# A decoder layer on one core: the convolution of the first merge tile is computed during attention, the key split moves into the compression stage, loads and waits are regrouped

### What is the reference?

```python
h = rmsnorm(x, attn_norm_g)
z = h @ w_in                          # q, keys/values, branch gates, GLU input, merge gates
attn = nsa(q, kc, vc, k_sel, v_sel, k_win, v_win, nsa_gates, slopes)
y_a = attn @ w_attn_out
# conformer_conv: GLU, then a causal depthwise convolution of 31 taps over 512 channels,
# LayerNorm, swish and a projection
u = a * sigmoid(g)
c = conv31(pad(u, 30), conv_w) + conv_b
y_c = silu(layernorm(c)) @ w_conv_out
mg = sigmoid(z[..., OFF_MERGE:] + merge_b)
x = x + (mg[..., :1024] * y_a + mg[..., 1024:] * y_c) @ w_out
# then the mixture of experts and the gated per-layer embedding
```

### What was edited?

- The constants stage issues only the first piece of the projection weights. The other four are issued in `project`, behind the loads of the first rows of x and of the gains. The zeros around the GLU output are stored near the end of `project`, from another zero area, in three stores.
- The block that splits the keys is gone; its four ScalarE copies and two VectorE subtractions are done in `compress`, as soon as the key rows are complete.
- TensorE no longer waits for GpSimd's four memsets at the start of attention; ScalarE waits for two of them ahead of tile 0 and for the others ahead of tile 1.
- The taps and the convolution input of tile 0 are loaded and transposed in `attend`, and the 124 VectorE operations of that tile's convolution are issued one at a time, one for every second score job from the 16th on. The input of tile 1 is loaded there too. The store of zeros to the expert output is done in four pieces with rows a quarter as long.
- In `merge` the convolution of tile j+1 is cut into six parts instead of four, and the addition of the gate bias moves behind the product that feeds the transposes. ScalarE's copy of the transposed rows moves ahead of the sigmoid, and TensorE waits for it only ahead of the second output product. Tile 0 takes the same order of work as the others. The router weights are loaded through SyncE's queue.

The diff, cut to its core (`...` marks what is left out):

```diff
             c = Chain(dve, s_dve)
-            nc.vector.memset(zrow[:, :, :], 0.0).then_inc(s_zero, 1)
...
         @block.sync
         def _(sp):
 
-            w_view = K.w_in[0].rearrange("(k p) n -> p k n", p=P)
-            for n, (o, m) in enumerate(CHUNKS):
-                sp.dma_start(K.w_proj[:, :, o:o + m], w_view[:, :, o:o + m]).then_inc(K.s_w[n], 16)
-
-            sp.wait_ge(s_zero, 1)
-            zt = K.zT_d.rearrange("(c p) t -> p c t", p=P)
-            sp.dma_start(zt[:, :, 0:HALO], zrow[:, :, 0:HALO]).then_inc(s_pad, 16)
-            sp.dma_start(zt[:, :, HALO + SEQ:ZT_COLS], zrow[:, :, :]).then_inc(s_pad, 16)
-            sp.wait_ge(s_pad, 32)
+            load_projection(sp, K, 0)
+
+
+def load_projection(eng, K, n):
+
+    o, m = CHUNKS[n]
+    eng.dma_start(K.w_proj[:, :, o:o + m],
+                  K.w_in[0].rearrange("(k p) n -> p k n", p=P)[:, :, o:o + m]).then_inc(K.s_w[n], 16)
...
+            for n in range(1, len(CHUNKS)):
+                load_projection(sp, K, n)
...
@@ -277,7 +276,13 @@
                 sp.dma_start(zT_view[:, :, ds(HALO + j * P, P)], zT[:, :, :]).then_inc(s_zst, 16)
             sp.sem_inc(s_zst, 16)
             tiles(sp, Chain(sp, c_none[0]), step)
+            zeros = K.vwin[:, 0:NCH, :, 0:HD]
+            sp.dma_start(zT_view[:, :, 0:HALO], zeros[:, :, 0, 0:HALO]).then_inc(s_pad, 16)
+            for g in range(NKV):
+                o = HALO + SEQ + g * HD
+                sp.dma_start(zT_view[:, :, o:o + HD], zeros[:, :, g, :]).then_inc(s_pad, 16)
             store_z(NT - 1)
+            sp.wait_ge(s_pad, 48)
...
@@ -541,6 +547,13 @@
                     posT = T[0:HD, a * CMP_BLOCK + half:(a + 1) * CMP_BLOCK]
                     nc.scalar.copy(kv2[half * HD:half * HD + HD, a, :, SEQ:SEQ + n],
                                    posT.unsqueeze(1).to_broadcast([HD, NKV, n])).then_inc(s_kv[a], 1)
+            act.wait_ge(s_rows, 1)
+            act.wait_ge(s_blocks, 1)
+            for g in range(NKV):
+                nc.scalar.copy(K.keyB[:, g, :], K.kselT[:, g, :]).then_inc(s_high, 1)
+            act.wait_ge(s_high, 2)
+            for g in range(NKV):
+                nc.scalar.copy(K.keyA[0:HD, g, :], K.keyB[0:HD, g, :].bitcast(F32)).then_inc(s_split, 1)
             for a in range(2):
                 act.wait_ge(s_h, a + 1)
                 nc.scalar.copy(bias[:, a:a + 1], H[2 * a][:, NC + 1:NC + 2]).then_inc(s_bs, 1)
...
-            key_rows(sel, sel, pick[HD:96, 0:1], 1)
+            key_rows(sel, sel, pick[HD:96, 0:1], 1).then_inc(s_rows, 1)
             dve.wait_ge(s_pos, 2)
             key_rows(K.kcT[HD:96, :, :], K.kcT[HD:96, :, :], pick[HD:96, 0:1], 2)
+            nc.vector.memset(K.zero_row[:, :], 0.0)
+            for g in range(NKV):
+                dve.wait_ge(s_high, g + 1)
+                nc.vector.tensor_tensor(K.keyA[HD:P, g, :], K.kselT[0:HD, g, :],
+                                        K.keyB[0:HD, g, :].bitcast(F32), ALU.subtract).then_inc(s_split, 1)
...
+            pool.sem_inc(s_blocks, 1)
...
-def split_keys(nc, K):
...
+    seq = first(0) + norms(0) + probs(0) + [("blocks", 0), ("taps", 0)] + window(0)
...
@@ -839,11 +836,22 @@
                     filled(sp, ("Q", t - 2, 1))
                     sp.wait_ge(s_aug, t - 1)
                 sp.dma_start(qrow[t % 2][:, :, :].rearrange("p h n -> p (h n)"), K.q_d[tile_at(t)]).then_inc(s_q[t % 2], 16)
+                if t == 0:
+                    sp.dma_start(oT[0:CW, :, :].rearrange("p k t -> p (k t)"), K.conv_w[0]).then_inc(s_tap, 16)
+                    sp.dma_start(op[0:NCH, 0:2, :].rearrange("p h n -> p (h n)"),
+                                 K.conv_b[0].rearrange("(c p) -> c p", p=P)).then_inc(s_tap, 16)
+                    sp.dma_start(K.conv_in[:, :, :], zT_view[:, :, 0:HALO + P]).then_inc(s_zin, 16)
+                if t == NT - 1:
+                    sp.wait_ge(s_conv, 1)
+                    sp.dma_start(K.conv_in[:, :, :], zT_view[:, :, P:HALO + 2 * P]).then_inc(s_zin, 16)
                 if t == 2:
                     load_merge_weights(sp, K, 0)
-                    sp.dma_start(K.y_d[NE * P:, :].rearrange("(b p) n -> p b n", p=P),
-                                 K.zero_row[:, :].unsqueeze(1).to_broadcast([P, MAX_BLK - NE, D])).then_inc(K.s_zero, 16)
-            sp.wait_ge(K.s_zero, 16)
+                    zeros = K.zero_row[:, :].unsqueeze(1).to_broadcast([P, MAX_BLK - NE, D // 4])
+                    for n in range(4):
+                        sp.dma_start(K.y_d[NE * P:, ts(n, D // 4)].rearrange("(b p) n -> p b n", p=P),
+                                     zeros).then_inc(K.s_zero, 16)
+            sp.wait_ge(K.s_zero, 64)
+            sp.wait_ge(s_zin, 32)
...
+                elif kind == "taps":
+                    pe.wait_ge(s_tap, 32)
+                    for k in range(NCH):
+                        nc.tensor.transpose(b[:, k, 0:CW], oT[0:CW, k, :], K.ident[0:CW, 0:CW])
+                    last = nc.tensor.transpose(b[:, 0, HD:HD + NCH], op[0:NCH, 0:2, :].rearrange("p h n -> p (h n)"),
+                                               K.ident[0:NCH, 0:NCH])
...
-            pe.wait_ge(s_z, 4)
...
@@ -1023,8 +1037,8 @@
                     filled(act, st)
                 if kind == "Q":
                     g = st[2]
-                    if t == 0 and g == 0:
-                        act.wait_ge(s_z, 4)
+                    if t < 2 and g == 0:
+                        act.wait_ge(s_z, 2 * t + 2)
...
+                elif kind == "taps":
+                    nc.scalar.copy(K.cwT[:, :, :], b[:, :, 0:CW])
+                    last = nc.scalar.copy(K.cbT[:, :], b[:, 0, HD:HD + NCH])
...
+            def convolve(n):
+
+                tap, k = divmod(n, NCH)
+                if n == 0:
+                    read(dve, ("taps", 0))
+                    dve.wait_ge(s_zin, 16)
+                c.sync(NCH - 1)
+                src, acc = K.conv_in[:, k, tap:tap + P], K.conv_acc[:, k, :]
+                if tap == 0:
+                    ins = nc.vector.tensor_scalar(acc, src, K.cwT[:, k, 0:1], K.cbT[:, k:k + 1], ALU.mult, ALU.add)
+                else:
+                    ins = nc.vector.scalar_tensor_tensor(acc, src, K.cwT[:, k, tap:tap + 1], acc,
+                                                         ALU.mult, ALU.add)
+                c.mark(ins)
+                if n == NCH * CW - 1:
+                    c.sync()
+                    dve.sem_inc(s_conv, 1)
+
             for st in order:
                 kind, t = st[:2]
-                if kind == "C":
+                if kind == "S":
+                    n = exp_of[st] - CONV_FROM
+                    if n >= 0 and n % 2 == 0 and n // 2 < NCH * CW:
+                        convolve(n // 2)
+                elif kind == "C":
...
         X = [ps(f"X{i}", [P, HALF]) for i in range(2)]
         T = [ps(f"T{i}", [P, 4, P]) for i in range(2)]
...
         @block.sync
         def _(sp):
-            sp.dma_start(zin[:, :, :], zT_view[:, :, 0:HALO + P]).then_inc(s_zl, 16)
+            sp.sem_inc(s_zl, 32)
...
                 if isinstance(j, int) and j == 0:
                     load_merge_weights(sp, K, 1)
+                    sp.dma_start(wr[:, :, 0:NG],
+                                 K.w_router_group[0].rearrange("(k p) n -> p k n", p=P)).then_inc(s_wo, 16)
+                    sp.dma_start(wr[:, :, NG:NL],
+                                 K.w_router_expert[0].rearrange("(k p) n -> p k n", p=P)).then_inc(s_wo, 16)
...
-                sp.wait_ge(s_cv, j + 1)
-                sp.dma_start(zin[:, :, :], zT_view[:, :, ds((j + 1) * P, HALO + P)]).then_inc(s_zl, 16)
+                    sp.wait_ge(s_cv, j + 1)
+                    sp.dma_start(zin[:, :, :], zT_view[:, :, ds((j + 1) * P, HALO + P)]).then_inc(s_zl, 16)
...
         @block.scalar
         def _(act):
-            act.dma_start(h2[0:CW, 0:CONV], K.conv_w[0]).then_inc(s_cl, 16)
...
-            act.wait_ge(s_ct, 1)
-            nc.scalar.copy(cwT[:, :, :], T[0][:, :, 0:CW])
-            nc.scalar.copy(cbT[:, :], T[0][:, 0, 64:64 + NCH]).then_inc(s_cte, 1)
-            act.dma_start(wr[:, :, 0:NG], K.w_router_group[0].rearrange("(k p) n -> p k n", p=P)).then_inc(s_wo, 16)
...
@@ -1291,9 +1325,9 @@
                 if now:
                     act.wait_ge(s_lx, j + 1)
                     nc.scalar.activation(lg[:, :], ln[:, :], ACT.Sigmoid).then_inc(s_sg, 1)
-                    sigmoids(j, 0)
                     act.wait_ge(s_tc, j + 1)
                     nc.scalar.copy(cT[:, :, :], T[0][:, :, :]).then_inc(s_cT, 1)
+                    sigmoids(j, 0)
                 if lag1:
                     for n in range(2):
...
         @block.tensor
         def _(pe):
-            pe.wait_ge(s_cl, 32)
-            for k in range(NCH):
-                nc.tensor.transpose(T[0][:, k, 0:CW], h2[0:CW, ts(k, P)], K.ident[0:CW, 0:CW])
-            nc.tensor.transpose(T[0][:, 0, 64:64 + NCH], h2[0:NCH, CONV:CONV + P], K.ident[0:NCH, 0:NCH])\
```

(75 more changed lines are left out.)

### What did one profiled run look like?

How to read it: one execution, slowest core, us unless ns; L and a number is a source line. 1 busy time by engine, 2 the same in 40 slices (tenths; PEclk the granted TensorE clock), 3 DMA queues, 4 the chain that set the end, 5 groups by cost and what they waited for, 6 DMA issues and landing times. The chain is left out here.

```text
span 4126.1 us, 46225 instructions
## 1 busy us (share of the span) xinstructions
PE 3805.1 (92%) x16522; PEld 2297.6 (56%) x16523; DVE 1666.0 (40%) x4259; ACT 921.2 (22%) x1784; POOL 422.6 (10%) x594
## 2 busy tenths in 40 slices
PE   6999987999999993899999999859999999998999
PEld 3555554555555551344444444448888888886444
DVE  1111115455556565776776776540001001001444
ACT  1111114444445551010110110101111111111332
POOL 1111123111112120000000000000000000000121
PEclk9999997999999996999999999869999999999999
DMA  3111115000000004011111111148735557665332
GB/s 138 49 46 53 47 37 214 6 11 6 11 6 11 11 11 169 19 45 52 34 44 50 33 47 37 50 177 324 277 142 202 217 201 266 227 249 225 114 114 97
DMA packets 171690, 419.80 MB, mean 102 GB/s; under 512 B 11701, under 2 KB 32185, under 8 KB 171608
## 3 DMA queue, kind: packets, MB, share of 16 engines
q1 hardware_dynamic: 138608, 309.87, 21.2%
q10 hardware_dynamic: 20200, 62.61, 3.9%
q0 software_dynamic: 12800, 46.27, 3.2%
HBM read 330.71 MB, written 88.01 MB: 101 GB/s over the span
## 5 line engine op out<-in xcount | busy, mean ns | idle before, releaser
L1450 DVE SCALAR_TENSOR_TENSOR d_conv_acc<-d_conv_in,d_conv_tapsT,d_conv_acc 128x128 f32<-128x128 f32 x2040 | 540.9, 344 | 0.0
L459 PE MATMUL a_Z<-w_proj,a_hT 128*128 128x512 f32 (+1 forms) x1280 | 505.4, 556 | 0.7 <-ACT a_hT L336 0.7
L1353 PE MATMUL d_G<-w_merge,d_hT 128*128 128x512 f32 x1024 | 448.6, 596 | 1.4 <-DMA d_hT<-hT_d 1.4
L459 PEld LDWEIGHTS a_Z<-w_proj,a_hT 128*128 128x128 f32 x1280 | 242.5, 190 | 253.0 <-issue 238.0
L1778 PEld LDWEIGHTS e_GT<-e_xT,w_gate 128*128 128x128 f32 x3008 | 344.5, 193 | 23.3 <-issue 23.3
L1778 PE MATMUL e_GT<-e_xT,w_gate 128*128 128x128 f32 x3008 | 344.9, 276 | 0.9 <-DVE e_xT L1822 0.9
L1783 PE MATMUL e_UT<-e_xT,w_up 128*128 128x128 f32 x3008 | 343.6, 275 | 0.0
L1783 PEld LDWEIGHTS e_UT<-e_xT,w_up 128*128 128x128 f32 x3008 | 339.7, 192 | 0.0
L1793 PE MATMUL e_Y<-w_down,e_hT 128*128 128x512 f32 x752 | 335.3, 599 | 0.0
L1353 PEld LDWEIGHTS d_G<-w_merge,d_hT 128*128 128x128 f32 x1024 | 193.7, 192 | 233.8 <-issue 232.4
L1059 ACT ACTIVATE b_pT_ring<-b_X 128x512 f32<-128x512 f32 x412 | 243.0, 598 | 243.3 <-PE b_X L980 200.5
(11 more groups left out here) (346 smaller groups left out, 4386.4 us busy)
## 6 DMA issues: line engine op xcount, KB each, us to landing
w_gate<-in_w_exp_gate SPq DMA_DIRECT2D x32, 2048.0 KB, 11.3
w_up<-in_w_exp_up SPq DMA_DIRECT2D x32, 2048.0 KB, 16.3
w_down<-in_w_exp_down SPq DMA_DIRECT2D x32, 2048.0 KB, 22.0
y_d<-e_y_rows ACTq DMA_DIRECT2D x47, 512.0 KB, 9.0
y_d<-zero_row SPq DMA_DIRECT2D x1, 16384.0 KB, 53.4
w_proj<-in_w_in SPq DMA_DIRECT2D x4, 2048.0 KB, 14.9
a_x_rows<-in_x SPq DMA_DIRECT2D x16, 512.0 KB
hT_d<-a_hT SPq DMA_DIRECT2D x16, 512.0 KB, 2.6
```

What stands on the lines that cost most here:

```text
L459: last = nc.tensor.matmul(Z[n][:, 0:m], hT[:, k, :], w[:, k, o:o + m], start=(k == 0), stop=(k == KD - 1))
L1353: last = nc.tensor.matmul(G[b][:, :], hT[:, k, :], K.wm[half][:, k, ts(b, HALF)], start=(k == 0), stop=(k == KD - 1))
L1450: ins = nc.vector.scalar_tensor_tensor(acc[:, k, :], src, cwT[:, k, t:t + 1], acc[:, k, :], ALU.mult, ALU.add)
```

### What were the times without the change?

| | before |
|---|---|
| median of 3 runs | 4129.35 us (4127.38 to 4130.25) |
| the profiled execution, its own time | 4127.68 us |
| its span | 4126.1 us |
| TensorE (PE) busy | 3805.1 us, 92% |
| TensorE weight loads (PEld), overlapping | 2297.6 us, 56% |
| VectorE (DVE) busy | 1666.0 us, 40% |
| ScalarE (ACT) busy | 921.2 us, 22% |
| GpSimd (POOL) busy | 422.6 us, 10% |
| mean granted TensorE clock, share of full speed | 0.965 |

### What did the forecast say?

The prediction took TensorE, busy 92% of the span, to bound the kernel, with gains mostly at the seams between stages. Its terms, 24 + 8 + 38 + 30 - 4 = 96 us, gave 4033 us, between 4012 and 4068.

### Faster or slower?

The kernel now needs 3.3% less time.

| | before | after |
|---|---|---|
| median | 4129.69 us (4127.38 to 4130.25, 4 runs) | 3993.03 us (3991.94 to 3993.69, 4 runs) |
| ratio to before | | 0.967, 95% interval 0.9653 to 0.9687 |
| span of the profiled execution | 4126.1 us | 3991.7 us |
| TensorE busy | 3805.1 us, 92% | 3782.6 us, 95% |
| VectorE busy | 1666.0 us | 1669.4 us |

The kernel is 136.7 us faster; the prediction had 96.

A forecast was written before the change was run, and what follows sets the result against it.

The forecast's parts named there:

- Start: Start of the kernel: x issued near 5 us, first product near 17 to 18 us instead of 41.94; 24 us gained.
- Split moved and memsets not waited for: Attention's start: only the load of q and two memsets remain, the split hides in the compression; 8 us gained.
- Cost of 124 more VectorE operations in attention: Attention: 124 operations enter VectorE's stream, which has room; with one bank for the taps, 4 us lost.
- Entry of the merge: Merge's start: TensorE goes on once constants land, near 1604 us; gate products cover the wait for rows; 38 us net.
- The loop: Merge loop: bias goes behind the rows, first output product covers the copy; of 27.0 and 10.1 us waits, 30 gained.
- The strongest way to the other side: Attention and merge: inserted operations delay maxima 0.34 us each, 42 in all; late loads eat merge gains; 4140 us, no chance given.

### Why was the prediction right in its direction and wrong in its size?

The kernel became 136.7 us faster (4129.69 to 3993.03 us), and the main cause is the new order of work in the merge loop. With that order alone in the kernel before, the time fell by 66.3 us; with the old order put back in the changed kernel, it rose by 66.8 us. The second part is the convolution of tile 0, computed in attention: put back at the start of the merge, it cost 27.6 us. The earlier load of x brought 24.0 us and the split of the keys moved into the compression together with the memsets not waited for 9.3 us, both read from the traces; no run isolated these two, nor the 9 us or so that are left.

- **Start: 24 us forecast, 24.0 measured.** With one weight piece ahead of the load of x instead of five and the stores of zeros, the first product starts at 17.9 us instead of 41.9.
- **Split moved and memsets not waited for: 8 forecast, 9.3 measured.** TensorE waits 4.24 us at attention's start, for the load of q, instead of 13.49. The split takes ScalarE 7.4 us in the compression, beside a TensorE product that ends 3.3 us later.
- **Cost of 124 more VectorE operations in attention: 4 forecast, 2.0 by the traces of before and after, 3.3 beside the kernel that has them in the merge.** They hardly hold TensorE up.
- **Entry of the merge: 38 forecast, 37.0 measured** up to tile 0's second gate product. The waits of 10.21 and 1.36 us for loads, of 34.59 us for the convolution and of 14.40 us for the normalised rows are gone; one of 27.24 us stands there now, for the constants.
- **The loop: 30 forecast, 64.3 measured** from there to the first gathered rows of the experts. This is the step that failed. The mechanism named for it, that the rows no longer wait for the bias and the first output product covers the copy, came about; but I took the two waits listed for 14 of the 16 tiles, 37.1 us, put their worth at 30, and took that for all that the old order costs. The slower clock behind the waits, tile 1's waits and the cost of a stop beyond its idle time stood in the sum at nothing.

What the loop really gave, from the two traces: 35.8 us of the listed waits (27.0 fell to 1.3, and 10.1 to nothing), 5.8 more than the 30. Tile 1, outside the stretch that I read, gave 7.3 (its convolution was waited for 5.2 us less, its rows 1.4 and its copy 0.7). Another 14.4 us are the duration of the first output products: they took 131.4 us in all and take 115.1, 16.3 less, of which 1.9 fell in tile 0 and so in the entry. Nearly all of this is clock: with the wait for the copy put back alone and no slow product, they take 116.3 us, so 1.2 of the 16.3 us come with the stop itself. The remaining 6.8 us are mostly what a stop costs beyond the idle time shown: 0.16 us a stop by two places read, about 5 us for two stops in each of 15 tiles, which is an estimate; 0.65 us of them are tile 1's first gate product (15.60 us instead of 16.25, behind a shorter wait).

The clock was the part that no list of waits could show, since TensorE counts as busy while it runs slowly. In the kernel before, a wait of 1.80 us for the rows, 0.65 us of transposes and a wait of 0.72 us for the copy stood in a row; the first wait was 14.40 us in tile 0, 1.38 in tile 1 and 3.54 in tile 2. In 9 of 16 tiles the product behind them was slow: it took 5.07 to 5.55 us instead of 3.60, and where the granted clock was read it lay between half speed (1.2 GHz) and full (2.4 GHz), 0.68 in the last tile. With the wait for the rows put back alone the product stayed at full speed, and with the wait for the copy put back alone it did too; the two together cost 8.2 us more than the sum of the two (51.3 against 43.1), and the first products alone took 8.5 us more than with the wait for the copy alone. The Trainium skill, "TensorE: Matmul & The Clock Gate", Part 1, says that a monitor halves this clock while the engine has little to do and that activity releases it. The traces agree: in the slowest such product, in the changed kernel with the loop's old order, behind waits of 3.53 and 0.72 us, the granted clock was 0.50, and it was back at 1.00 in the next product. Why it is some tiles and not others stays open. In the kernel before, from tile 3 on it was every second tile, with the same two waits in the tiles between. In the kernel with both waits put back, 13 tiles had the same 1.46 and 0.72 us, and the product was slow in four of them.

The strongest way to the other side, that the inserted operations hold TensorE up by 42 us and that late loads eat the merge's gain, did not come about: attention grew by 2.0 us, and the first tile of the merge ran without a stop behind the wait for the constants.

### What carries over to other kernels?

Put what another engine waits for ahead of what nobody waits for yet: here two additions of 1.28 us together, moved behind a multiplication of 0.68 us, and a wait moved behind one matrix product that doesn't need it, were worth 51.3 us of the 66.8 that the loop's whole new order is worth. The additions were costly in that place because they read a product that TensorE had only just finished. When short waits of TensorE stand close together, look at the duration and the granted clock of the work behind them, and price a removed wait with that and with what a stop costs beyond its idle time. And a pipeline's first tile can be prepared in the stage before, where its engine has room: 124 VectorE operations added 2 to 3 us there and saved some 31 in the merge.

### What did the runs show of the hardware that had not been expected?

- With two short stops of TensorE (1.46 and 0.72 us) and 0.65 us of work between them, the product behind them was slow in 4 of 13 tiles, and in a fifth where the first stop was 2.48 us: 5.37 us against 3.67 in the other tiles. With either stop alone, the first up to 2.49 us, it was slow in none. Behind one stop of 12.18 us the same product took 5.44 us, and behind one of 12.24 us in another kernel 4.54 us.
- A stop costs more than its idle time: shown as 0.72 us, it lengthened the sequence by 0.88 us (1.32 against 0.44 us from the start of the transposes to the start of the product).
- At the merge's entry the changed kernel still idles for 27.24 us while the constants and weights come in; from 1545 to 1572 us the DMA engines were busy for 0.86 of the time, at 331 GB/s, and TensorE's granted clock was 0.50. That part of the entry is one of transfers, and no run tried to move them.
